# A hybrid decoder trunk: projections between the differential units, and output matmuls between the forgetting units

## What was changed

Only u, dq and dk are projected ahead of attention. The other projections stand between the nine differential units (one a step, two at step 9). In layer 0 the tiles of states, their scans and rotations go between the differential units too, and GELU and the gated linear unit go to steps 10 to 14; in layer 1 the tiles of states stay between the projections of dq and dk, and GELU is at step 0. Three steps without a unit stand between the two kinds. Between the forgetting units TensorE makes 12 matmuls of the output projection, into the two banks that had held the state-space output. The score and exponential buffers lie in the fifth slot of the weight ring, and the weights take four slots.

```diff
-        s_buf = [cut(attn, 0, 2, L), cut(attn, 544, 2, L), cut(region["sinT"], 1088, 2, L)]
-        e_buf = [cut(attn, 1088, 2, L), cut(attn, 1632, 2, L), cut(region["sinT"], 544, 2, L)]
-        a_buf = cut(attn, 2176, 2, L)
-        aT_tail = cut(late, 7744, 2, 3, 64)
-        aT = cut(late, 5024, 2, 2, 2 * P)
+        s_buf, e_buf = ([cut(ring, 4 * SLOT + 544 * (3 * j + i), 2, L) for i in range(3)] for j in range(2))
+        a_buf = cut(ring, 4 * SLOT + 544 * 6, 2, L)
+        aT, aT_tail = cut(attn, 816, 2, 2, 2 * P), cut(attn, 1840, 2, 3, 64)
         o_buf_t, sq_o_t, rs_t = sb("o_buf", 2 * L), sb("o_square", 2 * L), sb("rstd", L)
-        t_dve2, t_pool2 = cut(late, 7744, L), sq_o_t[:, 0:L]
+        t_dve2, t_pool2 = cut(late, 7744, L), cut(attn, 2224, L)
...
+        def open_kept_group(pe, name, b):
+
+            groups[name] = kept[name] = (b, sum(g[0] == b for g in kept.values()))
+            return bank[b]
...
-        SLOTS = [0, 1, 2, 3, 4, 0, 1, 2] * DEPTH
+        SLOTS = [0, 1, 2, 3, 0, 3, 1, 2] * DEPTH
...
-            for name, lo, hi in (("u", 0, 256), ("fvg", 2304, 2564), ("dq", 256, 768), ("dk", 768, 1280),
-                                 ("dv", 1280, 1792), ("fqk", 1792, 2304)):
+            for name, lo, hi in (("u", 0, 256), ("dq", 256, 768), ("dk", 768, 1280), ("dv", 1280, 1792),
+                                 ("fvg", 2304, 2564), ("fqk", 1792, 2304)):
...
-        EARLY = (15, 13)
+        GAP = 3
+        STEPS = len(UNITS) + GAP + 2
+        FILLERS = {0: ("dv0",), 1: ("dv1",), 2: ("dv2",), 3: ("fv0",), 4: ("fv1",), 5: ("fv2",), 6: ("fg0",),
+                   7: ("fqk0",), 8: ("fqk1",), 9: ("fqk2", "fqk3")}
+        FORGET_AT = 7
+        OUT_EARLY = [{13: ((0, 2), (0, 3)), 14: ((0, 4), (0, 5)), 15: ((1, 2), (1, 3)), 16: ((1, 4), (1, 5)),
+                      17: ((0, 0),), 18: ((0, 1),), 19: ((1, 0),), 20: ((1, 1),)},
+                     {13: ((0, 0), (0, 1)), 14: ((0, 2), (0, 3)), 15: ((0, 4), (0, 5)), 16: ((1, 0), (1, 1)),
+                      17: ((1, 2),), 18: ((1, 3),), 19: ((1, 4),), 20: ((1, 5),)}]
+        GELU_AT = (10, 0)
         POOL_PHASES = 6
+
+        def at(s):
+
+            if 0 <= s < KIND_UNITS:
+                return s
+            if KIND_UNITS + GAP <= s < len(UNITS) + GAP:
+                return s - GAP
+            return None
+
+        def heads_last_at(s):
+            return at(s) is not None and heads_last(at(s))
...
-        GLU_AT = 2
-        SSM_AT = [{6: 0, 7: 1, 8: 2, 9: 3, 10: 4, 11: 5, 12: 6, 13: 7},
-                  {0: 0, 1: 1, 3: 2, 4: 3, 6: 4, 7: 5, 9: 6, 10: 7}]
...
+            def tile_of_states(l, i):
+                if i < NST:
+                    ssm_in(l, i)
+                if i >= 2:
+                    ssm_out(l, i - 2)
+
             def mixer_inputs(l, n):
...
                 for m in range(2):
...
+                    features(l, n, "u", m, m == 0)
+                for j in range(2 * DH):
+                    features(l, n, ("dq", "dk")[j // DH], j % DH)
+                    if l:
+                        if j == 0:
+                            ssm_weights(l)
+                        tile_of_states(l, j)
+                if l == 0:
+                    ssm_weights(l)
+                scores(l, 0)
+                scores(l, 1)
+                if l:
+                    tile_of_states(l, NST)
+                    tile_of_states(l, NST + 1)
+                scores(l, 2)
+
+            def filler(l, n, key):
+                i = int(key[-1])
+                if key.startswith("dv"):
+                    tokens(l, "dv", "dv", 512, i)
+                elif key.startswith("fv"):
+                    tokens(l, "fvg", "fv", 256, i)
+                else:
+                    features(l, n, "fvg" if key == "fg0" else "fqk", i)
...
-            def attention(l, projections):
-                scores(l, 0)
-                scores(l, 1)
-                ssm_out(l, NST - 2)
-                ssm_out(l, NST - 1)
-                scores(l, 2)
-                for u in range(len(UNITS) + 2):
-                    if u < len(projections):
-                        projections[u]()
-                    if u + 3 < len(UNITS):
-                        scores(l, u + 3)
-                    if 1 <= u <= len(UNITS) and heads_last(u - 1):
-                        values(l, u - 1)
-                    if u >= 2 and heads_last(u - 2) and UNITS[u - 2][0] == "d":
-                        head_norm(l, u - 2)
-                    if u < len(UNITS):
-                        turn_probs(l, u)
-                    if u == GLU_AT:
+            def attention(l, n):
+                for s in range(STEPS):
+                    if l == 0 and s < NST + 2:
+                        tile_of_states(l, s)
+                    for key in FILLERS.get(s, ()):
+                        filler(l, n, key)
+                    if s >= 0 and at(s + 3) is not None:
+                        scores(l, at(s + 3))
+                    if heads_last_at(s - 1):
+                        values(l, at(s - 1))
+                    if heads_last_at(s - 2) and UNITS[at(s - 2)][0] == "d":
+                        head_norm(l, at(s - 2))
+                    if at(s) is not None:
+                        turn_probs(l, at(s))
+                    if s == GELU_AT[l] + 2:
                         glu(l)
+                    for i, k in OUT_EARLY[l].get(s, ()):
+                        output_early(l, i, k)
...
+            def output_early(l, i, k):
+
+                name = f"rt0{i}" if l else f"r0{i}"
+                first = name not in groups
+                b = open_kept_group(pe, name, 6 + i) if first else bank[6 + i]
+                mix_ready(l, k)
+                if l:
+                    w = chunk_ready(pe, f"out1{i}")
+                    mm(b[:, :], mixedT[:, k, N_META:N_META + P], w[:, k, :], first, False)
+                else:
+                    w = chunk_ready(pe, "out00")
+                    mm(b[:, 0:L], w[:, k, P * i:P * i + P], mixedT[:, k, :], first, False)
 
             def output_projection_features(l):
                 for half in range(2):
                     w = chunk_ready(pe, f"out{l}{half}")
                     for m in range(4):
                         name = f"r{l}{4 * half + m}"
-                        b = open_group(pe, name)
-                        for k in range(KD):
+                        early = half == 0 and m < 2
+                        b = bank[6 + m] if early else open_group(pe, name)
+                        for k in range(6 if early else 0, KD):
                             if half == 0 and m == 0:
                                 mix_ready(l, k)
                             ins = mm(b[:, 0:L], w[:, k, P * m:P * m + P], mixedT[:, k, :], k == 0, k == KD - 1)
                         close_group(ins, name)
-                    pe.wait_ge(bank_full[groups[name][0]], groups[name][1] + 1)
-                    pe.sem_inc(chunk_used, 1)
+                    last_group[where[f"out{l}{half}"]] = name
...
-                        b = open_group(pe, name)
-                        for k in range(KD):
+                        b = open_group(pe, name) if t else bank[6 + half]
+                        for k in range(0 if t else 6, KD):
                             if half == 0 and t == 0:
                                 mix_ready(l, k)
                             mm(b[:, :], mixedT[:, k, tok], w[:, k, :], k == 0, False)
...
-                for i in [i for i in range(NST) if i not in VECTOR_TURNS]:
+                def rotate(i):
                     pool.wait_ge(ev("w_ready"), before_layer(l, "w_ready") + i + 1)
                     if i >= 2:
                         pool.wait_ge(ev("y_done"), before_layer(l, "y_done") + i - 1)
                     g.tensor_tensor(x0, x0, t_pool, ALU.subtract)
                     g.tensor_tensor(x1, x1, t_pool2, ALU.add).then_inc(ev("x_pool"), 1)
                     turned_states(pool, l, i)
+
+                if l:
+                    for i in range(NST):
+                        if i not in VECTOR_TURNS:
+                            rotate(i)
                 for u in range(KIND_UNITS):
                     unit_probs(l, u)
+                    if l == 0 and u < NST and u not in VECTOR_TURNS:
+                        rotate(u)
...
-                gelu(l)
-                for u in range(len(UNITS) + 2):
-                    if u + 2 < len(UNITS):
-                        unit_scores(l, u + 2)
-                    if u + 1 < len(UNITS):
-                        unit_probs(l, u + 1)
-                    if u >= 3 and heads_last(u - 3) and UNITS[u - 3][0] == "d":
-                        head_norm(l, UNITS[u - 3][1])
-                    if u == 1:
+                for s in range(STEPS):
+                    if at(s + 2) is not None:
+                        unit_scores(l, at(s + 2))
+                    if at(s + 1) is not None:
+                        unit_probs(l, at(s + 1))
```

(159 more changed lines are left out.)

88 lines of the change are left out of this document (14 added, 74 removed).

## What the kernel has to compute

```python
def reference(...):                      # 2 layers, 272 tokens (16 meta + 256), width 1024
    for l in range(DEPTH):
        h = _rmsnorm(res, norm_mix_g[l])
        u, dq, dk, dv, fq, fk, fv, fg = jnp.split(h @ w_in[l], offs, axis=-1)
        ssm_out = _s5(u, ...)            # 16 groups x 64 complex states, scan over time,
                                         # then GELU and a gated linear unit (GLU)
        diff_out = _diff_attention(...)  # 4 heads: softmax(q1 k1) - lam * softmax(q2 k2), times v, RMSNorm
        log_f = jax.nn.log_sigmoid(fg + fox_forget_b[l])
        fox_out = _forgetting_attention(...)  # 4 heads: softmax(q k + cum(log_f)[t] - cum(log_f)[s]) v
        mixed = jnp.concatenate([ssm_out, diff_out, fox_out], axis=-1)
        res = res + mixed @ w_out[l]
        h = _rmsnorm(res, norm_ffn_g[l])
        res = res + (_swiglu(h, ...) if l % 2 == 0 else _moe(h, ...))   # dense; top 2 of 8 experts
    return _rmsnorm(res, final_norm_g)[:, N_META:]
```

## Where the time went without the edit

| what | value |
|---|---|
| median of 3 runs | 1608.35 us (1607.38 to 1608.85) |
| span of the profiled execution | 1603.8 us |
| TensorE matmul busy | 1546.9 us (96%) |
| VectorE busy | 1227.1 us (77%) |
| ScalarE busy | 973.1 us (61%) |
| GpSimd busy | 203.6 us (13%) |
| TensorE's share of the chain that ended last | 89% |
| output projection, layer 0 | first matmul at 181.7 us, last at 212.7 us |
| output projection, layer 1 | first matmul at 584.8 us, last at 619.4 us |

### One profiled run, no edit

One profiled execution on the slowest core, in us unless ns is written; L12 is line 12 of the kernel. 1 busy time (PEld: TensorE's weight loads), 2 busy tenths in 40 slices (PEclk: granted clock), 3 DMA queues, 4 the chain that ended last, 5 costly groups with the idle time before them and its releaser, 6 DMA issues.

```text
span 1603.8 us, 21755 instructions
## 1 busy us (share of the span) xinstructions
PE 1546.9 (96%) x7530; PEld 1249.7 (78%) x7530; DVE 1227.1 (77%) x1297; ACT 973.1 (61%) x1228; POOL 203.6 (13%) x244
## 2 busy tenths in 40 slices
PE   7999989999999988999999999999999999999997
PEld 5646779999865655888888888888888888888885
DVE  5878448645556643988988988888888888888897
ACT  1314333433311433888888888888888888888785
POOL 4455000120034401600000000000000000001100
PEclk9998799999999978999999999999999999999999
DMA  8401148954441105999999999999999999999993
GB/s 279 145 0 54 28 143 257 310 178 144 166 150 53 53 27 196 371 394 382 381 393 369 378 391 365 388 393 359 387 393 352 395 394 354 395 392 357 349 393 130
DMA packets 210602, 442.61 MB, mean 276 GB/s; under 512 B 13602, under 2 KB 40808, under 8 KB 210552
## 3 DMA queue, kind: packets, MB, share of 16 engines
q1 hardware_dynamic: 203832, 427.45, 73.6%
q0 software_dynamic: 3200, 11.56, 2.1%
q10 hardware_dynamic: 3520, 2.95, 0.7%
HBM read 426.17 MB, written 15.76 MB: 276 GB/s over the span
## 4 chain that ended last, share of the span: by engine, by line
PE 89%; DVE 5%; ACT 2%; DMA 1%; issue 1%; POOL 1%; DVEq 0%; ACTq 0%; POOLq 0%
PE bank L402 87%; PE bank L819 1%; DMA weight_ring<-in_moe_w 1%; PE bank L565 0%; PE bank L783 0%; DVE weights_lo L1834 0%; DMA late_region<-in_x 0%; PE bank L749 0%; DVE late_region L364 0%; DVE hT L1493 0%; DVE rstd L1484 0%; DVE cosT L365 0%; ACT late_region L1141 0%; ACT weights_hi L1141 0%; DVE rstd L1480 0%
## 5 line engine op out<-in xcount | busy, mean ns | idle before, releaser
L1834 DVE TENSOR_TENSOR weights_lo<-weight_ring,weights_hi 128x2048 fp32r<-128x2048 f32 x338 | 772.3, 2290 | 126.3 <-ACT weights_hi L1141 126.2
L1141 ACT ACTIVATE weights_hi<-weight_ring 128x1024 fp32r<-128x1024 f32 x676 | 712.2, 1061 | 162.1 <-PE bank L402 150.1
L402 PE MATMUL bank<-weights_hi,expert_hT_hi 128*128 128x512 f32 x896 | 353.9, 395 | 2.7 <-DVE expert_hT_lo L1897 2.1
L402 PE MATMUL bank<-weights_hi,expert_hT_lo 128*128 128x512 f32 x896 | 349.7, 390 | 0.0
L402 PE MATMUL bank<-weights_lo,expert_hT_hi 128*128 128x512 f32 x896 | 349.1, 390 | 0.0
L402 PEld LDWEIGHTS bank<-weights_hi,expert_hT_hi 128*128 128x128 f32 x896 | 168.4, 188 | 37.0 <-issue 2.3
L402 PEld LDWEIGHTS bank<-weights_hi,expert_hT_lo 128*128 128x128 f32 x896 | 168.1, 188 | 35.9
L402 PEld LDWEIGHTS bank<-weights_lo,expert_hT_hi 128*128 128x128 f32 x896 | 168.4, 188 | 33.5
L402 PE MATMUL bank<-weights_hi,expert_gT_hi 128*128 128x512 f32 x448 | 175.1, 391 | 0.0
L402 PE MATMUL bank<-weights_hi,expert_gT_lo 128*128 128x512 f32 x448 | 174.5, 389 | 0.0
L402 PE MATMUL bank<-weights_lo,expert_gT_hi 128*128 128x512 f32 x448 | 174.4, 389 | 0.0
(11 more groups left out here) (325 smaller groups left out, 1644.8 us busy)
## 6 DMA issues: line engine op xcount, KB each, us to landing
weight_ring<-in_moe_w SPq DMA_DIRECT2D x336, 1024.0 KB, 8.0
weight_ring<-in_dense_w SPq DMA_DIRECT2D x32, 1024.0 KB, 7.2
weight_ring<-in_w_in SPq DMA_DIRECT2D x8, 2048.0 KB, 13.1
weight_ring<-in_w_out SPq DMA_DIRECT2D x4, 2048.0 KB, 7.7
h_slots<-attn_temps SPq DMA_DIRECT2D x12, 514.0 KB, 9.9
attn_temps<-h_slots POOLq DMA_DIRECT2D x7, 514.0 KB, 7.4
y_slots<-hT POOLq DMA_DIRECT2D x7, 512.0 KB, 5.6
y_slots<-attn_temps SPq DMA_DIRECT2D x5, 512.0 KB, 10.4
```

Source lines behind the costliest of these rows:

```text
L402: return nc.tensor.matmul(o, lhsT, rhs, start=start, stop=stop)
L1141: return nc.scalar.activation(dst, src, ACT.Copy)
L1834: v.tensor_tensor(w_lo[:, m % SPLITS, :], mslot(m), w_hi[:, m % SPLITS, :].bitcast(F32), ALU.subtract).then_inc(ev("split_lo"), 1)
```

## Forecast, written ahead of the run

TensorE was taken as the bound only half of the time: full in projections and state matmuls, starving in the attention units. 1608.4 - 7 (layer 1) - 1.5 (layer 0) = 1600 us, expert stage unchanged; range 1587 to 1612 us.

## On the chip

The kernel needs nearly the same time, 0.23% more.

The changed kernel took 1610.6 us in the median of 20 runs (1607.3 to 1612.4), against 1606.0 us (1603.2 to 1609.8) for the kernel before in 20 runs on the same chips. The ratio is 1.0023, with a 95% interval of 1.0016 to 1.0031: 3.7 us slower, within 2.6 and 5.0 us. The profiled execution of the changed kernel has a span of 1607.9 us.

The account below looks back on a forecast made before the run.

Parts of the forecast that it names:

- Layer 1 keeps its states among the projections, so nothing new gets in the way.: Layer 1, states beside projections: no new obstacle, so 7 us gained of the 13 us lost there.
- The projections between the differential units, which were to cover their latency chains: Attention: value, gate and forgetting projections placed between the nine differential units cover those units' latency chains; no separate size given.
- The 13 and 20 us that I had counted as lost: TensorE's lost time by clock-weighted busy time: 20 us in layer 0 (120 to 200 us), 13 in layer 1 (520 to 600).
- The output matmuls between the forgetting units: Forgetting units: 12 early output matmuls per layer, 5.8 us in layer 0 and 11.3 in layer 1, can sink into holes.
- a net gain of only 1.5 us: Layer 0, doubtful: scans move beside the units in strict order and GELU comes late, so only 1.5 us gained net.
- The slower way that I had named: Layer 0 loses 12 us to serial scan, rotation, unit and late GELU; layer 1 wins 7: 1613 us; chance of slower 0.18.

## Afterwards

### Why the prediction was wrong

The forecast was 1600 us, 8.5 us faster than the 1608.4 us known then, with a range of 1587 to 1612 us; measured were 1610.6 us against 1606.0 us, a ratio of 1.0023, or 3.7 us slower. The time lies in the range, but the direction was the other one.

**Main cause.** In layer 1 the change leaves TensorE nothing to do while the last tile of states is scanned and rotated. The kernel before had two projection groups (dk3 and dv0), 11 us of matmuls, between that tile's input matmuls and attention; the changed kernel has none, waits 7.1 us and then works on at a lowered clock. With two groups (dv0 and dv1) put right behind the last tile, nothing else of the order of the states changed and the projections left between the differential units moved up by two steps, the kernel took 1597.7 us, 0.9949 of the time before (0.9933 to 0.9966). By the ratios that is 12 us less than the changed kernel, three times the measured loss. Layer 1 then took 197.4 us, as long as in the kernel before with the early output matmuls alone (197.5 us). With the states spread over eleven projections and none behind the last tile, TensorE still waited 5.6 us there and the kernel took 1606.8 us. What is left of the price of the new order lies in layer 0, and its cause is open (below).

**"Layer 1 keeps its states among the projections, so nothing new gets in the way."** This step failed. The states did stay among projections, but the projections that had followed them were moved into attention. I put the price of the new order in layer 1 at nothing; I summed busy time and did not follow the latency of the last tile. Instead of 7 us gained, layer 1 lost 3.3 us (204.6 to 207.9 us from its first projection to the first expert matmul). The price by itself was 10.4 us with the early output matmuls in both kernels (197.5 to 207.9 us) and 11.3 us with them in neither (204.6 to 215.9 us).

**The projections between the differential units, which were to cover their latency chains.** This failed too. The 13 and 20 us that I had counted as lost lay almost wholly among the forgetting units. Up to the first forgetting scores the kernel before lost only 3.6 us in layer 0 and 2.7 in layer 1, so there was next to nothing to cover there, and whatever was moved in had to leave a place where it was needed. The windows of 40 us that I used were too coarse to see this: the cut by stage shows it at once. The order of projections and states by itself costs 21 us (ratio 1.0129, the change without its early output matmuls), and among the forgetting units nothing is won by it: they lose 18.8 and 11.0 us then, against 16.6 and 11.6 before.

**The output matmuls between the forgetting units.** This was right in mechanism, and in size for both layers together. I had 5.8 and 11.3 us that could sink into holes, 17.1 together. Put alone into the kernel before they brought 16 us (1592.1 us, ratio 0.9902), and taken out of the changed kernel they cost 17 us. By layer it was not so: in the profiles they shortened layer 0 by 6.4 us and layer 1 by 7.1 us in the kernel before, and by 10.8 and 8.0 us in the changed kernel. They also kept the clock higher: 0.70 and 0.88 in the mean of the two forgetting stretches against 0.56 and 0.74. My sum did not carry these 17.1 us as a term, though. It had gains of 7 and 1.5 us by layer, half as much, and did not say what would eat up the rest; the measured price of the new order, 19 to 21 us, is the term that is missing from it.

**Layer 0, "a net gain of only 1.5 us".** Near the mark as a net, and by luck: from 40 us to the first dense matmul it took 183.3 us before and 182.9 to 184.7 us in four profiles of the new layer 0. Two larger parts cancel there. With the early matmuls alone the dense stage began after 176.9 us, so what else was changed in layer 0 costs 6 to 8 us. The trace of the changed kernel has single waits of 4.1 us (TensorE behind VectorE, which had scanned and turned a tile and went on to a head's norm) and 3.8 us (ahead of the gated linear unit, behind the late GELU with its reciprocal of 3.55 us on VectorE). Behind the first the clock was 0.50 for about 12 us; at the second it had been 0.50 since 160 us, 3 us ahead of the wait, and it was so up to 170 us. That these two waits make up the loss of layer 0 is argued from the trace and not shown: the one run that put layer 0's states back among the projections ran into a wait of 11.3 us for weights that VectorE had not prepared yet (1625.0 us).

**The slower way that I had named** (1613 us: layer 0 loses 12 us, layer 1 wins 7) had the right time within 3 us and the layers wrong. That it came so near was luck.

### What to carry to other kernels

Ready matmuls are a stock that can be spent once: before moving some into a hole, look at what they cover where they stand, above all behind the last item of a chain that runs over other engines. There the chain's full latency (here 11 us of scan and rotation) needs work behind it. That work must stand ahead of the chain's last step in TensorE's order, and it must not need a bank that one of the same engines frees only after the chain. To find holes, cut the windows at the stages' own events, and count length less busy time times granted clock for each.

### What the runs showed of the hardware

GpSimd and VectorE slow each other only in some forms of instruction. Groups of VectorE instructions of the changed kernel, 434 to 560 us, beside which GpSimd rotates:

```profile
L1640 DVE TENSOR_TENSOR_SCAN late_region<-small,late_region 128x272 f32<-128x272 f32 x8 | 8.0, 998 | 0.3
L1641 DVE TENSOR_TENSOR_SCAN late_region<-small,late_region 128x272 f32<-128x272 f32 x8 | 7.3, 912 | 0.3
L1638 DVE TENSOR_TENSOR late_region<-late_region 128x272 f32<-128x272 f32 x8 | 6.3, 784 | 0.0
L1637 DVE TENSOR_TENSOR late_region<-late_region 128x272 f32<-128x272 f32 x8 | 6.1, 762 | 0.8
L1631 DVE TENSOR_TENSOR late_region<-bank,cosT 128x272 f32<-128x272 f32 x8 | 3.5, 441 | 13.7 <-PE bank L424 13.5
```

In the kernel before the same five took 779, 724, 573, 575 and 439 ns in the mean. The sums and scans, which read two operands from SBUF, became up to 37% slower in the mean (single scans 1.16 us instead of 0.72); the multiply that reads a PSUM bank and one table stayed at 0.44 us. GpSimd's operations, 0.76 us otherwise, took 0.84 to 1.17 us beside the sums and scans. What GpSimd executes counts too: in layer 0 of the changed kernel two scans beside its products with a scalar took 0.72 us each, as short as alone (111.5 to 112.9 us), though the products took 0.94 and 0.79 us instead of 0.61. The Trainium skill, page "GPSIMD Engine Reference", section "1. Specifications", says that GpSimd's SBUF interfaces are shared with VectorE, with contention for instructions with two SBUF inputs; the traces agree. What I had not expected is that it made no difference to the time: layer 1 was as fast with these slow scans (197.4 us) as with the short ones (197.5 us).

In the changed kernel TensorE stood idle from 496.3 to 499.5 us, with dv behind the output matmuls of the states in its order. The input of dv was ready, its weights in all likelihood too (in the run with dv right behind the last tile it ran from 490.8 us on without a wait), and its bank had been freed by this work of VectorE:

```profile
494.89 0.92 DVE L1702 SCALAR_TENSOR_TENSOR weight_ring<-bank,causal_mask 128x272 f32<-128x272 f32 x2
```

Even so dv began only at 502.6 us, behind those output matmuls. The Trainium skill, page "TensorE: Matmul & The Clock Gate", section "Step-by-step: what each phase is for", says that matmuls stay in program order and only weight loads are pulled ahead; the trace agrees.

The granted clock follows such holes with a cost of its own. In the changed kernel it was 0.76 in the mean of the 10 us behind the 7.1 us of waiting, while TensorE was busy all the time, and 1.00 in the same windows when dv filled the hole. Of the 10.5 us won in layer 1 by that run, 7.1 us are the wait; of the rest, 10 x (1.00 - 0.76) = 2.4 us are this clock.
